# A fourth slot of high parts for a raw weight slot, and weights split three quads ahead

## The chip, the cores and the metric

The kernel runs on one core of one Trainium2 chip. The metric is the device time of one execution in microseconds, the median of several runs. All inputs stand in HBM, and the result is written back to HBM.

## The reference

The reference is a stack of four transformer layers over 256 tokens with a model width of 2048, all in float32: an even layer (neighbourhood attention, a gated delta rule in chunks, attention on a memory of 256 tokens), an odd layer (differential attention, memory attention), and two hybrid layers (latent attention, a spatial gating unit, gated linear attention, merged by sigmoid gates). Each layer has the same outline:

```python
h = rmsnorm(x, ln_g)
proj = h @ w_in                      # 2048 x 6680, 7168, 14416 and 14416 columns
...                                  # the branches, small matmuls of 128 x 128 and 128 x 256
return x + merged @ w_out            # 2048 x 2048
```

The weights are read once each: 504 blocks of up to 512 rows by 512 columns, 511 MB in all. The products with them are the bulk of the work.

## The kernel before

**Weights in quads.** `plan` cuts every weight matrix into chunks of up to 512 output columns, and every chunk into quads: four blocks of 128 rows (four k-steps), 1 MB at full width. 504 quads are worked off in one fixed order. TensorE needs each float32 weight as two fp32r parts, so a quad goes through four stations:

- SyncE (`sp_quad`, L317) starts the load of quad a into raw slot a % SLOTS. It first waits until TensorE has used quad a - SLOTS whole (L316).
- ScalarE (`act_split`, L330) copies the raw quad to its high part w_hi, in slot a % HI_SLOTS, in two halves. It waits for the load (L325), and for each half until TensorE has used that half of quad a - HI_SLOTS (L328).
- VectorE (`lo_half`, L340) subtracts: w_lo = raw - w_hi. It waits for the high half (L339). The low part is written over the raw quad: w_lo and raw are the same memory (L154).
- TensorE (`pe_fill`, L377 to L379) makes six matmuls for each k-step, 24 for a quad: high by high, low weight by high input, high weight by low input, for two blocks of 128 tokens.

**Sizes before.** SLOTS is 5, HI_SLOTS is 3, LEAD is 2. A slot takes 8 KB in each partition, raw or high.

**The order of the work.** Each engine has one instruction stream, written out by hand as an alternation of fills and visits. A fill of n on TensorE issues n k-steps. The same fill on ScalarE and VectorE (`act_fill` L393, `dve_fill` L404) splits quads: where the k-step at the head of a quad q stands in the stream, quads up to q + LEAD are split there. Since splits are in order, one quad is split at each such point, called a crossing below. Between the fills stand the visits, the small work of the branches: TensorE issues some small matmuls or transposes into a `tb` bank, ScalarE or VectorE takes the bank over, and TensorE uses the result one or two visits later. So whatever stands behind a split in the stream of ScalarE or VectorE waits until the split is done.

**The stretches.** The gated delta rule (`pe_dn_visit`, `act_dn_visit`, `dve_dn_visit`, 160 visits over 104 k-steps, 225 to 521 us), even attention (to 600 us), differential attention (`pe_df_visit`, 780 to 1000 us), latent attention (`pe_mla_visit`, 1320 to 1400 and 2275 to 2355 us) have visits that follow each other closely. In the gate and branch products of the hybrid layers (1660 to 2060 us and 2620 us to the end) there are fills almost alone.

**At the start** SyncE issues the loads of quads 0 to SLOTS - 1 among the pieces of x, then tables and the memory tokens, then the rest of the quads (L2740 to L2751).

Of the kernel before, what the change touches and what calls it, by code (L numbers as in the profile page):

```python
# [46 lines left out]
GLA_TAU = 16.0  # L47
ROPE_THETA = 10000.0

SLOTS = 5  # L50
HI_SLOTS = 3
LEAD = 2
LO_ENGINE = ('dve', 'dve')


# [73 lines left out]
def place_memory(k, nc, slab):  # L129
    at = [slab]  # L130

    def take(name, shape, dt, offset=None):
        size = int(np.prod(shape[1:])) * (2 if dt == BF16 else 4)
        if offset is None:
            offset = at[0]
            at[0] += (size + 31) // 32 * 32
        t = nc.alloc_sbuf_tensor_at(name, list(shape), dt, offset=offset)
        return t
# [13 lines left out]
    slots = at[0] = (at[0] + 63) // 64 * 64  # L152
    k.raw = take("raw", [128, SLOTS, 4, CW], F32)
    k.w_lo = take("w_lo", [128, SLOTS, 4, CW], F32R, slots)  # L154
    k.w_hi = take("w_hi", [128, HI_SLOTS, 4, CW], F32R)
    at[0] += 256
# [156 lines left out]
def sp_quad(k, sp, a):  # L313
    ch, j = k.quads[a]
    if a >= SLOTS:
        sp.wait_ge(k.half_used, 2 * (a - SLOTS) + 2)  # L316
    sp.dma_start(k.raw[:, a % SLOTS, :, :ch.width],  # L317
                 ch.w[:, ch.order[j], :, ch.col:ch.col + ch.width]).then_inc(k.raw_loaded[a % SLOTS], 16)


def act_split(k, act, upto):

    for a in range(k.split_at["act"], min(upto, len(k.quads))):
        width = k.quads[a][0].width
        act.wait_ge(k.raw_loaded[a % SLOTS], 16 * (a // SLOTS + 1))  # L325
        for half in range(2):
            if a >= HI_SLOTS:
                act.wait_ge(k.half_used, 2 * (a - HI_SLOTS) + half + 1)  # L328
            rows = slice(2 * half, 2 * half + 2)
            act.activation(k.w_hi[:, a % HI_SLOTS, rows, :width], k.raw[:, a % SLOTS, rows, :width],  # L330
                           ACT.Copy).then_inc(k.hi_ready, 1)
    k.split_at["act"] = max(k.split_at["act"], upto)


def lo_half(k, e, a, half, ready):
# [4 lines left out]
    e.tensor_tensor(k.w_lo[:, a % SLOTS, rows, :width], k.raw[:, a % SLOTS, rows, :width],  # L340
                    k.w_hi[:, a % HI_SLOTS, rows, :width].bitcast(F32), ALU.subtract).then_inc(ready, 1)

# [8 lines left out]
def dve_split(k, dve, upto):  # L351
    for a in range(k.split_at["dve"], min(upto, len(k.quads))):
        for half in range(2):
            if k.quads[a][0].lo[half] == "dve":
                lo_half(k, dve, a, half, k.lo_ready["dve"])
    k.split_at["dve"] = max(k.split_at["dve"], upto)


def pe_fill(k, pe, n):

    for at in range(k.fill_at["pe"], k.fill_at["pe"] + n):
# [10 lines left out]
        x_hi, x_lo = ch.x(kt)  # L372
        wh, wl = k.w_hi[:, a % HI_SLOTS, kk, :ch.width], k.w_lo[:, a % SLOTS, kk, :ch.width]
        for t in range(TILES):
# [10 lines left out]
def chunk_ended(k, at):  # L385

    ch, j = k.quads[at // 4]
    return ch if at % 4 == 3 and j == ch.nq - 1 else None


def act_fill(k, act, n):
    for at in range(k.fill_at["act"], k.fill_at["act"] + n):
        act_split(k, act, at // 4 + 1 + LEAD)  # L393
        ch = chunk_ended(k, at)
# [7 lines left out]
def dve_fill(k, dve, n):  # L402
    for at in range(k.fill_at["dve"], k.fill_at["dve"] + n):
        dve_split(k, dve, at // 4 + 1 + LEAD)  # L404
        ch = chunk_ended(k, at)
# [2466 lines left out]
```

## Time and profile before

| | us |
|---|---|
| median of 3 runs | 3067.97 (3066.21 to 3068.48) |
| profiled execution | 3065.94 |
| its span, first to last instruction | 3064.1 |
| TensorE matmuls busy | 3016.8 (98%) |
| VectorE busy | 1792.8 (59%) |
| ScalarE busy | 1530.3 (50%) |
| mean busy share of the DMA engines, weight queue | 50.8% |

Busy is the share of time in which an engine executes; TensorE's matmuls overlap, so that its busy time says only when it was not idle. Times in rows are microseconds from the start of the span unless they are marked ns. SPq is the DMA queue of SyncE: its rows are the issues of loads.

### The profile page before, as it was taken

Reading aid. Unit: us, or ns where it says so; the run is one execution under the profiler, and the core shown is the slowest. Engines: PE = TensorE matmul, PEld = TensorE weight load, DVE = VectorE, ACT = ScalarE, POOL = GpSimd, SP = SyncE. Lnnn points to the kernel's source line nnn. Section 1 sums busy time; section 2 is a strip of 40 time slices with the busy share of each in tenths; the row PEclk is TensorE's granted clock in tenths of the full one; section 3 lists DMA queues with packets and bytes.
Section 4 is the critical chain, followed back from the end, with each engine's and each line's share of the span. In section 5 each row is a group of like instructions: output and inputs, shape, how many; then the busy total and the mean of one; then the engine's idle time right before and its main releaser. Section 6 shows DMA issues by size and latency. Waiting matters only on the chain.

```text
span 3064.1 us, 36667 instructions
## 1 busy us (share of the span) xinstructions
PE 3016.8 (98%) x14964; PEld 2563.1 (84%) x14964; DVE 1792.8 (59%) x2308; ACT 1530.3 (50%) x2371; POOL 10.8 (0%) x10
## 2 busy tenths in 40 slices
PE   8999999999999999999999999999999999999999
PEld 7878888888888888888888888888989888888887
DVE  5776665555556555855755455555665666545554
ACT  6654435555556545545455444444555446444442
POOL 0000000100000000000000000000000000000000
PEclk9999999999999999999999999999999999999999
DMA  8553223466554556635545556555644544555654
GB/s 291 168 173 101 73 94 104 138 207 229 170 173 157 202 185 203 196 117 174 165 158 190 192 193 221 191 188 200 192 148 154 169 161 165 193 192 193 219 192 151
DMA packets 273431, 534.89 MB, mean 175 GB/s; under 512 B 8912, under 2 KB 50000, under 8 KB 271216
## 3 DMA queue, kind: packets, MB, share of 16 engines
q1 hardware_dynamic: 269552, 511.33, 50.8%
q10 hardware_dynamic: 3712, 21.23, 1.8%
q8 instruction: 118, 1.93, 0.2%
q14 instruction: 49, 0.40, 0.0%
HBM read 523.09 MB, written 9.44 MB: 174 GB/s over the span
## 4 chain that ended last, share of the span: by engine, by line
PE 87%; DVE 6%; ACT 4%; DVEq 2%; issue 1%; DMA 0%; ACTq 0%; SPq 0%
PE acc L377 26%; PE acc L379 26%; PE acc L378 25%; DVE w_lo L340 2%; PE tb L678 1%; ACT w_hi L330 1%; PE tb L882 1%; PE tb L2257 1%; PE tb L892 1%; PE tb L2132 1%; DVE c_out L779 0%; DVE stat L2084 0%; PE tb L2130 0%; DVE sq L2082 0%; PE tb L1151 0%
## 5 line engine op out<-in xcount | busy, mean ns | idle before, releaser
L340 DVE TENSOR_TENSOR w_lo<-raw,w_hi 128x1024 fp32r<-128x1024 f32 (+3 forms) x1008 | 1140.0, 1169 | 652.6 <-ACT w_hi L330 642.8
L330 ACT ACTIVATE w_hi<-raw 128x1024 fp32r<-128x1024 f32 (+3 forms) x1008 | 985.2, 1016 | 553.3 <-PE acc L379 524.8
L377 PE MATMUL acc<-w_hi,x_hi 128*128 128x512 f32 (+4 forms) x2880 | 1119.9, 389 | 7.0 <-DVE w_lo L340 7.0
L379 PE MATMUL acc<-w_hi,x_lo 128*128 128x512 f32 (+4 forms) x2880 | 1086.3, 377 | 0.0
L378 PE MATMUL acc<-w_lo,x_hi 128*128 128x512 f32 (+4 forms) x2880 | 1084.7, 377 | 0.0
L377 PEld LDWEIGHTS acc<-w_hi,x_hi 128*128 128x128 f32 x2880 | 543.4, 189 | 99.1 <-DVE w_lo L340 8.5
L379 PEld LDWEIGHTS acc<-w_hi,x_lo 128*128 128x128 f32 x2880 | 542.1, 188 | 93.0
L378 PEld LDWEIGHTS acc<-w_lo,x_hi 128*128 128x128 f32 x2880 | 543.7, 189 | 83.3
L377 PE MATMUL acc<-w_hi,mB_hi 128*128 128x512 f32 x256 | 100.6, 393 | 0.0
L379 PE MATMUL acc<-w_hi,mB_lo 128*128 128x512 f32 x256 | 99.8, 390 | 0.0
L378 PE MATMUL acc<-w_lo,mB_hi 128*128 128x512 f32 x256 | 99.6, 389 | 0.0
L440 ACT ACTIVATE gate<-acc,stat 128x512 f32<-128x512 f32 x48 | 30.4, 686 | 89.2 <-PE acc L379 89.2
L944 ACT ACTIVATE dn<-tb 128x384 f32<-128x384 f32 x48 | 23.5, 490 | 89.3 <-PE tb L882 89.0
L379 PEld LDWEIGHTS acc<-w_hi,mB_lo 128*128 128x128 f32 x256 | 48.1, 188 | 10.2
L378 PEld LDWEIGHTS acc<-w_lo,mB_hi 128*128 128x128 f32 x256 | 48.1, 188 | 9.8
L377 PEld LDWEIGHTS acc<-w_hi,mB_hi 128*128 128x128 f32 x256 | 48.1, 188 | 9.5
L377 PE MATMUL acc<-w_hi,mem_hi 128*128 128x512 f32 x128 | 52.4, 410 | 3.1 <-DVE w_lo L340 3.1
L377 PE MATMUL acc<-w_hi,yB_hi 128*128 128x512 f32 x128 | 50.8, 397 | 1.6 <-DVE yB_lo_na L699 1.4
L379 PE MATMUL acc<-w_hi,mem_lo 128*128 128x512 f32 x128 | 51.0, 398 | 0.0
L378 PE MATMUL acc<-w_lo,mem_hi 128*128 128x512 f32 x128 | 51.0, 398 | 0.0
L377 PE MATMUL acc<-w_hi,oB 128*128 128x512 f32 x128 | 50.8, 397 | 0.0
L377 PE MATMUL acc<-w_hi,yaT_hi 128*128 128x512 f32 x128 | 50.4, 394 | 0.0
(485 smaller groups left out, 3401.6 us busy)
## 6 DMA issues: line engine op xcount, KB each, us to landing
raw<-in_h_w_in SPq DMA_DIRECT2D x184, 1024.0 KB, 4.9
raw<-in_o_w_in SPq DMA_DIRECT2D x56, 1024.0 KB, 5.1
raw<-in_e_w_in SPq DMA_DIRECT2D x48, 1024.0 KB, 5.0
raw<-in_h_w_branch SPq DMA_DIRECT2D x48, 1024.0 KB, 5.0
raw<-in_h_w_out SPq DMA_DIRECT2D x32, 1024.0 KB, 5.0
raw<-in_h_w_in SPq DMA_DIRECT2D x40, 768.0 KB, 4.3
raw<-in_e_w_out SPq DMA_DIRECT2D x16, 1024.0 KB, 5.0
raw<-in_o_w_out SPq DMA_DIRECT2D x16, 1024.0 KB, 5.0
```

What stands on the lines that cost most here:

```text
L330: act.activation(k.w_hi[:, a % HI_SLOTS, rows, :width], k.raw[:, a % SLOTS, rows, :width], ACT.Copy).then_inc(k.hi_ready, 1)
L340: e.tensor_tensor(k.w_lo[:, a % SLOTS, rows, :width], k.raw[:, a % SLOTS, rows, :width], k.w_hi[:, a % HI_SLOTS, rows, :width].bitcast(F32 ...
L377: pe.matmul(out, x_hi[:, tok], wh, start=first, stop=False)
L378: pe.matmul(out, x_hi[:, tok], wl, start=False, stop=False)
L379: mm = pe.matmul(out, x_lo[:, tok], wh, start=False, stop=last)
L440: ins = act.activation(k.gate[:, n % 2, t, :], k.acc[ch.c % 2][t][:, :], ACT.Sigmoid, scale=k.stat[:, ch.rstd + t:ch.rstd + t + 1])
L678: mm = pe.transpose(k.tb[2 * (g % 2)][:, (2 * j + t) * 128:(2 * j + t + 1) * 128], src(j, t), k.ident)
L882: mm = pe.matmul(X[:, h, :], m.Am[:, h, :], m.T[:, h, :], start=True, stop=True)
L892: mm = pe.matmul(Y[:, h, :], m.U[:, h, :], m.Y[:, h, :], start=True, stop=True)
L944: ins = act.activation(m.Y[:, :, :], X, ACT.Copy)
L2132: mm = pe.matmul(out, k.h_rT[:, b, t, :], k.h_rT[:, b, 2:3 + t, :].rearrange("p b d -> p (b d)"), start=False, stop=True)
L2257: mm = pe.matmul(k.tb[2 * (level % 2) + s // 4][:, (s % 4) * 128:(s % 4) * 128 + 128], lhs, rhs, start=True, stop=True)
```

## The change

Three constants. One of the five raw slots is given up, and its 8 KB of each partition become a fourth slot of high parts; the total stays the same. The splits are made three quads ahead.

```diff
-SLOTS = 5
-HI_SLOTS = 3
-LEAD = 2
+SLOTS = 4
+HI_SLOTS = 4
+LEAD = 3
```

So the wait at L316 is for quad a - 4 instead of a - 5, the wait at L328 for quad a - 4 instead of a - 3, and at the crossing into quad q ScalarE and VectorE split quad q + 3 instead of q + 2. At the start, quad 4 is no longer loaded ahead of the tables and the memory tokens but behind them, when quad 0 has been used.

## Rows read from the trace of the kernel before

**Rows 1.** The page's busy time of each engine: us, share, instructions.

```profile
PE 3016.8 (98%) x14964; PEld 2563.1 (84%) x14964; DVE 1792.8 (59%) x2308; ACT 1530.3 (50%) x2371; POOL 10.8 (0%) x10
```

**Rows 2.** Waits of TensorE, whole span: us in total, times, longest.

```profile
PE acc L377 <- DVE w_lo L340: 10.1, 8, 3.1
...
PE tb L882 <- DVE dn L988: 4.2, 2, 2.1
PE tb L875 <- DVE dn L988: 2.1, 1, 2.1
```

**Rows 3.** Stretches: length, busy of PE, PEld, DVE, ACT, POOL; clock; DMA.

```profile
242.60:246.00 3.40, 3.40 (x11) 2.82 (x12) 3.33 (x7) 0.00 (x0) 0.00 (x0) 0.50 0.00 0
...
318.60:322.00 3.40, 3.40 (x24) 3.14 (x25) 2.38 (x4) 1.77 (x2) 0.00 (x0) 1.00 0.00 0
```

**Rows 4.** Timeline in the gate products: start, us, instruction, idle before.

```profile
1689.96 5.81 SPq L317 DMA_DIRECT2D raw<-in_h_w_branch  x2
...
1687.31 1.06 ACT L330 ACTIVATE w_hi<-raw 128x1024 fp32r<-128x1024 f32 x1 [1.72 <-PE acc L379]
1689.97 1.06 ACT L330 ACTIVATE w_hi<-raw 128x1024 fp32r<-128x1024 f32 x1 [1.60 <-PE acc L379]
```

**Rows 5.** Loads in the delta rule and narrow ones: KB, median us to landing.

```profile
raw<-in_e_w_in SPq DMA_DIRECT2D x24, 1024.0 KB, 5.0
...
raw<-in_h_w_in SPq DMA_DIRECT2D x40, 768.0 KB, 4.3
```

**Rows 6.** Timeline of one crossing in the delta rule, four engines.

```profile
302.28 10.55 SPq L317 DMA_DIRECT2D raw<-in_e_w_in  x2
...
303.70 2.00 ACT L330 ACTIVATE w_hi<-raw 128x1024 fp32r<-128x1024 f32 x2
...
304.79 2.36 DVE L340 TENSOR_TENSOR w_lo<-raw,w_hi 128x1024 fp32r<-128x1024 f32 x2 [4.39 <-ACT w_hi L330]
307.07 1.64 DVE L993 TENSOR_SCALAR dn<-tb,stat 128x128 f32<-128x128 f32 x6
...
308.15 0.83 PE L870 MATMUL tb<-dn,dn 128*128 128x128 f32 x6
```

**Rows 7.** Timeline of another crossing in the delta rule.

```profile
245.95 11.90 SPq L317 DMA_DIRECT2D raw<-in_e_w_in  x2
...
248.87 2.36 DVE L340 TENSOR_TENSOR w_lo<-raw,w_hi 128x1024 fp32r<-128x1024 f32 x2 [0.91 <-ACT w_hi L330]
...
251.75 0.94 PE L882 MATMUL tb<-dn,dn 128*128 128x128 f32 x6 [0.27 <-DVE dn L1020]
```

**Rows 8.** The low-part subtractions from 222 to 521 us: count, duration ns min/median/max.

```profile
L340 DVE TENSOR_TENSOR w_lo<-raw,w_hi x56: 681/1218/1226, 226.9 to 518.7; 128x1024 fp32r<-128x1024 f32 x48, 128x512 fp32r<-128x512 f32 x8
```

**Rows 9.** Timeline of a crossing in the differential attention.

```profile
826.87 6.71 SPq L317 DMA_DIRECT2D raw<-in_o_w_in  x2
...
829.90 0.68 DVE L1763 COPY o_qkT<-tb 128x512 f32<-128x512 f32 x1
...
833.03 1.24 PE L1705 MATMUL tb<-o_qkT 128*128 128x256 f32 x5
```

**Rows 10.** Timeline of a crossing in the latent attention.

```profile
1345.17 12.27 SPq L317 DMA_DIRECT2D raw<-in_h_w_in  x3
...
1347.54 1.83 DVE L340 TENSOR_TENSOR w_lo<-raw,w_hi 128x768 fp32r<-128x768 f32 x2 [3.72 <-ACT w_hi L330]
...
1349.53 0.61 DVE L2196 SCALAR_TENSOR_TENSOR z_a<-tb,stat,z_a 128x128 f32<-128x128 f32 x2
...
1352.00 0.27 PE L2122 MATMUL tb<-consts,mq 128*128 128x128 f32 x1
```

**Rows 11.** Timeline of the start: loads behind the tables, one split.

```profile
19.28 23.55 SPq L317 DMA_DIRECT2D raw<-in_e_w_in  x5
...
36.92 2.01 ACT L330 ACTIVATE w_hi<-raw 128x1024 fp32r<-128x1024 f32 x2 [2.69 <-DMA raw<-in_e_w_in]
```

**Rows 12.** Timeline of one wait of TensorE for a low part.

```profile
1283.63 0.44 PE L377 MATMUL acc<-w_hi,x_hi 128*128 128x384 f32 x1 [1.66 <-DVE w_lo L340]
```

## The prediction

> **What bounds the kernel now.** I read the page's busy times first: TensorE is busy 3016.8 us of a span of 3064.1 [rows 1], so it idles 47 us, and nothing can be won beyond that and what a slower clock costs. VectorE and ScalarE, at 59% and 50%, have time to spare on average; the question is only whether they are in time. So next the waits of TensorE by releaser: for weights it waits 10.1 us in 8 places, and the other entries are visits, small matmuls that wait for VectorE or ScalarE [rows 2]. Then the granted clock. It is 1.00 almost throughout, and falls to 0.50 for 6.8 us once and for 3.4 us four times before the last stores; a row for one such stretch is in [rows 3]. TensorE had stood still for 2.1 us or longer just before each of them; the standstill of 2.1 us ahead of the first row is the L875 entry [rows 2]. After the standstill of 2.06 us that ends at 318.6 the clock stayed at 1.00 [rows 3]. The half rate costs half of each stretch, 1.7 us for 3.4 us. Last, the timelines around single crossings, since the change moves nothing but what happens there.
>
> **What the change does to a crossing.** The three constants give no new instruction and drop none: 504 loads, 1008 copies, 1008 subtractions as before, at the same places in the streams, each for a quad one further on. What changes is two waits.
>
> The wait for the high slot is the same point in time as before: at the crossing into quad q, ScalarE splits q + 3 and waits for the use of q + 3 - 4 = q - 1; before, it split q + 2 and waited for q + 2 - 3 = q - 1. The wait for the load is new in effect. Before, quad q + 2 was loaded into the slot of q - 3, long free: in the gate products the second half's copy starts at 1689.97, 0.01 us after TensorE's end of a quad, which is the SPq issue at 1689.96 [rows 4]; the data lay there. After, quad q + 3 takes the slot of q - 1, so its load is issued just when TensorE ends q - 1, that is, at the crossing itself. A 1 MB load lands 5.0 us after its issue, one of 768 KB 4.3 us [rows 5]. So at every crossing ScalarE stands for up to 5.0 us for a load that has only begun, VectorE stands for ScalarE, and all visits behind that split in both streams stand with them. SyncE issues the same loads one quad later; nothing else is queued behind them on SPq in the steady part.
>
> **Where fills stand alone** this costs nothing. In the gate products a quad takes 5.44 us (two issues 5.81 us apart less the row's 0.37) [rows 4]. There the split of q + 3 ends 5.0 + 1.1 + 2.4 = 8.5 us after the end of q - 1, and TensorE wants it 16.3 us after it: 7.8 us to spare. And the weights do not come three quads ahead in any useful sense: before, their second halves were copied from 1689.97 on and ready some 2.3 us later, two quads (10.9 us) ahead of need less that, 8.6 us. The cover in time is about the same. I take 0 for these stretches; below nothing they cannot go, as TensorE does not wait there.
>
> **In the delta rule** the visits follow closely. At 302.28 TensorE ends a quad; ScalarE splits from 303.70, VectorE subtracts from 304.79 until 307.15, L993 follows at 307.07, and TensorE uses its result at 308.15, at once when it is there [rows 6]. After: landing at 307.28, split until 309.28, subtraction 308.4 to 310.8, so L993 and TensorE are 3.6 us late. At 245.95 it is the same with 3.2 us: subtraction until 254.4 instead of 251.2, and TensorE at 251.75 already waited 0.27 us for what follows it [rows 7]. The 56 subtractions are 28 quads [rows 8]; for the 27 whose crossing lies in the stretch, the same subtraction gives VectorE 2.0 to 6.0 us of delay, 3.6 in the mean. Cover is what TensorE has in hand before it wants the late result: nothing in the two examples, 1 to 2 us elsewhere; I take 0.7. Sum: 27 x (3.6 - 0.7) = 78 us. Bounds: 27 x 1.5 = 40 if cover is twice the guess and stalls merge; 27 x 3.6 = 97 with none. A gain is no bound here: in this stretch TensorE waits for no weights.
>
> **The clock in the delta rule.** About 20 of these 27 standstills would be over 2.1 us. Of the seven standstills of 2.0 us or more in the trace behind the first transposes, five were followed by half clock, so 20 x 5/7 x 1.7 = 24 us. Bounds 0 and 27 x 1.7 = 46.
>
> A rule of the Trainium skill stands beside this term. TensorE: Matmul & The Clock Gate, section "HAM oscillation", describes a kernel whose every K-tile waits for its load and then starts at half clock, each time. By it the term would be the upper bound, 46 us instead of 24.
>
> **The other visits.** Differential attention: at 826.87 a quad ends; with the load at 831.87 the split ends at 833.9 and the subtraction at 835.3; L1794 and the copy L1763 (ended 830.58) follow and end at 836.8, and TensorE wants them at 833.03 [rows 9], 3.75 us late. Each of the six heads has one place like it, three as bad, the others milder: 23 us. Latent attention: at 1345.17 a quad ends; landing 1349.5, subtraction until 1352.1 instead of 1349.37, so the result of the first L2196 comes at 1352.9 instead of 1350.1, and TensorE wants it at 1352.00 [rows 10]: 0.9 us. Some 34 crossings in two layers at 0.8: 28 us. Convolution and even attention, gone through alike: 11 us. Together 62 us, bounds 20 and 130, and half clock behind the longer ones, 10 us.
>
> **The start.** Quad 4, loaded early before, is now issued behind tables and memory tokens in the place of today's quad 5, whose load lands at 36.92 though SyncE issued it at 19.28 [rows 11]. Its low part would be ready near 40.2, and TensorE wants it at 36.8: 3 us.
>
> **What is gained.** The weight waits happen where VectorE or ScalarE is long at something else, as at 1283.63, behind an L340 that VectorE reached late [rows 12]. Splitting one quad earlier in the stream moves those splits by 4 to 5 us, more than the longest wait of 3.1 [rows 2], so all 10.1 us go, and with them the half clock behind the longest one, 6.8 us at half rate, 3.4 us. Together 13.5 us, the most that this change can win.
>
> DMA: Bandwidth & Descriptors of the Trainium skill, section "Rules for kernel authors", says to issue a load early and wait on its semaphore late. The change does the reverse, later issue and earlier wait; by that rule alone it should lose, as in the sum.
>
> **Sum.** 3065.9 + 78 + 24 + 62 + 10 + 3 - 13.5 = 3229 for the profiled execution; the median of the runs is 2 us above it, so 3231.
>
> **Rivals.**
> - Faster: the load wait is hidden, because ScalarE comes to the crossing 5 us or more after TensorE's end of the quad. Then only the gain is left: 3068 - 13.5 = 3054. It decides at an arrival 5.0 us behind the issue; the rows show 1.4 us [rows 6] and 0.01 us [rows 4]. Chance 0.05.
> - No change, 3068: the delays are there but every visit has cover, and the gain is eaten by the start and some late loads. It would need 3.6 us of cover in the delta rule; TensorE has none in [rows 6, 7]. Chance 0.04.
> - The change does not do what it says: the lead is still bound by TensorE's own use of the slots, as reckoned for the fills, and the delta rule has more cover than the two crossings show. Delta rule 40, others 20, no half clock, start 3, gain 13.5 at most: 3068 + 50 = 3118. Chance 0.16.
> - Much slower: cover is nowhere. Delta rule 97, half clock 46, others 130 with 30 of half clock, start 3, and the gain lost to new weight waits: 3068 + 306 = 3374. Chance 0.08.
>
> **How the numbers follow.** The forecast, 3231, has 0.67. The range from 3112 to 3340 leaves out the first two rivals and most of the last, some 0.17, and takes in the bounds of the delta rule, the clock and the other visits. A measurement of this kernel can tell about 0.2% (6 us) from no change: faster 0.05, same 0.04, slower 0.91.
>
> **What would show it.** In the profile after, ScalarE's idle time before L330 should be put down to raw loads rather than to TensorE: some hundreds of waits, most between 2 and 5 us. TensorE's weight wait should go from 10.1 us to near the start's 3. Its waits for visits should grow from 37 us to about 170, most between 225 and 521 us, with the half-clock stretches there going from three to some fifteen. The gate products should take the same time to within 1 us in 400. I am wrong if L330 waits for loads and the delta rule is no longer (cover), if weight waits grow in the gate products (loads too late), or if L330 does not wait for loads at all.

## The result and the profile after

The changed kernel takes 3275.55 us (median of 3 runs, 3273.62 to 3281.05) against 3067.97 us: a ratio of 1.0684, 95% interval 1.0668 to 1.0699. It is slower by 207.6 us. The forecast was 3231 us, in a range from 3112 to 3340: the direction and the mechanism were right, the size was 44.6 us short. The profiled execution is the one of 3273.62 us, with a span of 3271.8 us and a mean granted clock of 0.974; before, the span was 3064.1 us.

The page of the kernel after: busy time of each engine, the shares of the chain that ended last, and the two groups of the splits (busy us, mean ns of one, idle time before them and what ended most of it).

```profile
PE 3085.4 (94%) x14964; PEld 2610.5 (80%) x14964; DVE 1781.7 (54%) x2308; ACT 1511.9 (46%) x2371; POOL 8.8 (0%) x10
...
PE 78%; DMA 10%; DVE 6%; ACT 4%; DVEq 1%; issue 1%; SPq 0%; ACTq 0%
...
L340 DVE TENSOR_TENSOR w_lo<-raw,w_hi 128x1024 fp32r<-128x1024 f32 (+3 forms) x1008 | 1138.6, 1173 | 1274.7 <-ACT w_hi L330 1271.9
L330 ACT ACTIVATE w_hi<-raw 128x1024 fp32r<-128x1024 f32 (+3 forms) x1008 | 968.7, 1010 | 1358.8 <-DMA raw<-in_h_w_in 642.2
```

The counts of instructions are those of [rows 1]; TensorE is busy 94% of its span instead of 98%. The chain now runs through loads for 10% of the span, and ScalarE's idle time before L330 ends with a raw load. Waits of ScalarE in the kernel after, whole span (us in total, times, longest us):

```profile
ACT w_hi L330 <- DMA raw<-in_h_w_in: 642.2, 199, 9.3
ACT w_hi L330 <- DMA raw<-in_e_w_in: 165.2, 51, 11.0
ACT w_hi L330 <- DMA raw<-in_h_w_branch: 151.7, 48, 5.2
ACT w_hi L330 <- DMA raw<-in_o_w_in: 133.2, 41, 7.0
```

Waits of TensorE in the kernel after, whole span, in the same columns:

```profile
PE tb L882 <- DVE dn L1020: 18.7, 6, 4.3
PE tb L851 <- DVEq L971: 15.5, 4, 6.9
PE tb L2138 <- ACT h_prob L2161: 14.1, 6, 3.2
PE tb L1705 <- DVE o_qkT L1763: 14.1, 4, 3.7
...
PE tb L882 <- DVE dn L988: 11.3, 3, 5.4
...
PE acc L377 <- DVE w_lo L340: 6.4, 2, 3.8
...
PE acc L377 <- ACT mv L419: 5.3, 2, 2.8
...
PE tb L678 <- DVE yB_lo L699: 5.1, 1, 5.1
...
PE tb L2122 <- DVE z_a L2196: 1.9, 4, 0.5
```

L882 after L988, 4.2 us before [rows 2], is 11.3 us, and entries from 12 to 19 us have appeared above it, all for visits. The same crossing as in [rows 6], in the timeline of the kernel after (start, us, engine, instruction, and in brackets the idle time before it and what ended it):

```profile
346.07 0.37 SPq L317 DMA_DIRECT2D raw<-in_e_w_in  x1
...
351.28 2.00 ACT L330 ACTIVATE w_hi<-raw 128x1024 fp32r<-128x1024 f32 x2 [3.67 <-DMA raw<-in_e_w_in]
...
352.37 2.36 DVE L340 TENSOR_TENSOR w_lo<-raw,w_hi 128x1024 fp32r<-128x1024 f32 x2 [8.33 <-ACT w_hi L330]
354.65 1.64 DVE L993 TENSOR_SCALAR dn<-tb,stat 128x128 f32<-128x128 f32 x6
...
355.57 0.94 PE L870 MATMUL tb<-dn,dn 128*128 128x128 f32 x6 [3.46 <-DVE dn L993]
```

TensorE ends the quad at 346.07 and SyncE issues the load. The copy, which waits for it, begins 5.21 us later; the subtraction follows, then the visit's L993, and TensorE has stood 3.46 us for it. In [rows 6] the copy began 1.42 us after the issue and L870 followed with no idle time; the prediction said 3.6 us for this place.

Stretches of the kernel after: length, busy us of PE, PEld, DVE, ACT, POOL (with counts), granted clock, DMA share, GB/s. The first is the delta rule (quads 36 to 62), the second the odd layer's attention and what stands around it (quads 105 to 145), the third and fourth are single stretches at half clock.

```profile
235.70:620.90 385.20, 304.71 (x1765) 264.63 (x1763) 184.10 (x289) 134.82 (x230) 2.80 (x2) 0.90 0.23 73
892.90:1196.60 303.70, 277.86 (x1218) 227.43 (x1217) 151.44 (x190) 152.64 (x331) 0.00 (x0) 0.94 0.46 152
...
319.20:326.00 6.80, 5.80 (x19) 4.92 (x20) 3.06 (x4) 0.80 (x2) 0.00 (x0) 0.50 0.00 0
513.80:524.00 10.20, 7.43 (x34) 7.14 (x35) 6.23 (x13) 3.09 (x8) 0.00 (x0) 0.50 0.00 1
```

A clock of 0.90 over 385.2 us means 2 x 0.10 x 385.2 = 77 us at half rate (1.2 instead of 2.4 GHz), and 0.94 over 303.7 us means 36 us; the trace's own clock records give 78.5 and 34.1.

From the first matmul of the same quads to the next such point, the loss divides like this. Standstill is the sum of the gaps between TensorE's matmuls; a us at half clock counts as half a us lost.

| stretch (quads) | length before, after | more standstill | more at half clock |
|---|---|---|---|
| delta rule (36-62) | 290.6, 385.2 | 65.7 | 68.3 |
| odd layer (105-145) | 262.1, 303.6 | 25.3 | 34.1 |
| latent attention, both layers (197-215, 367-383) | 222.8, 248.3 | 16.2 | 17.0 |
| convolution and even attention (24-35, 63-79) | 185.1, 205.5 | 15.1 | 13.7 |
| even output and the next layer's start (80-104) | 145.7, 153.7 | 5.3 | 6.8 |
| first stretches of the two hybrid layers (170-196, 340-366) | 258.1, 273.1 | 9.5 | 10.2 |
| spatial gating units (234-252, 402-420) | 245.6, 242.3 | -2.2 | 0 |
| gate products (253-339, 421-502) | 931.1, 934.0 | 1.9 | 0 |
| whole span | 3064.1, 3271.8 | 139 | 148 |

139 + 148 / 2 = 213 us, against 207.7 us by the spans: the loss is standstill and half clock, and nothing of note beside them. The count is a little high, because half clock while TensorE stands costs nothing: in the row from 513.80 it is busy for 7.43 of the 10.20 us.

### The profile page after: what moved, and what is told of

It is laid out like the page before. It is cut to its first block, busy times and chain, and to the rows that moved or that the text cites. A ratio compares the mean times of both kernels' runs of the same rounds, so it can differ in the third digit from the quotient of the medians.

```text
span 3271.8 us, 36666 instructions
## 1 busy us (share of the span) xinstructions
PE 3085.4 (94%) x14964; PEld 2610.5 (80%) x14964; DVE 1781.7 (54%) x2308; ACT 1511.9 (46%) x2371; POOL 8.8 (0%) x10
## 4 chain that ended last, share of the span: by engine, by line
PE 78%; DMA 10%; DVE 6%; ACT 4%; DVEq 1%; issue 1%; SPq 0%; ACTq 0%
PE acc L377 23%; PE acc L379 23%; PE acc L378 23%; DMA raw<-in_e_w_in 4%; DVE w_lo L340 3%; ACT w_hi L330 3%; DMA raw<-in_h_w_in 2%; DMA raw<-in_o_w_in 1%; PE tb L678 1%; PE tb L2257 1%; PE tb L882 1%; PE tb L892 1%; PE tb L1705 1%; DMA raw<-in_h_w_ukv 1%; DMA raw<-in_o_w_mem_kv 0%
## 5 line engine op out<-in xcount | busy, mean ns | idle before, releaser
L340 DVE TENSOR_TENSOR w_lo<-raw,w_hi 128x1024 fp32r<-128x1024 f32 (+3 forms) x1008 | 1138.6, 1173 | 1274.7 <-ACT w_hi L330 1271.9
L330 ACT ACTIVATE w_hi<-raw 128x1024 fp32r<-128x1024 f32 (+3 forms) x1008 | 968.7, 1010 | 1358.8 <-DMA raw<-in_h_w_in 642.2
L377 PE MATMUL acc<-w_hi,x_hi 128*128 128x512 f32 (+4 forms) x2880 | 1134.4, 394 | 12.3 <-DVE w_lo L340 6.4
L379 PE MATMUL acc<-w_hi,x_lo 128*128 128x512 f32 (+4 forms) x2880 | 1098.7, 382 | 0.0
L378 PE MATMUL acc<-w_lo,x_hi 128*128 128x512 f32 (+4 forms) x2880 | 1097.3, 381 | 0.0
L377 PEld LDWEIGHTS acc<-w_hi,x_hi 128*128 128x128 f32 x2880 | 553.3, 192 | 104.9 <-DVE w_lo L340 8.0
L379 PEld LDWEIGHTS acc<-w_hi,x_lo 128*128 128x128 f32 x2880 | 551.0, 191 | 94.4
L378 PEld LDWEIGHTS acc<-w_lo,x_hi 128*128 128x128 f32 x2880 | 552.9, 192 | 84.8
L377 PE MATMUL acc<-w_hi,mB_hi 128*128 128x512 f32 x256 | 100.7, 394 | 1.5 <-DVE mB_lo L699 1.3
L882 PE MATMUL tb<-dn,dn 128*128 128x128 f32 x288 | 44.9, 297 | 29.9 <-DVE dn L1020 18.7
L882 PEld LDWEIGHTS tb<-dn,dn 128*128 128x128 f32 x288 | 41.9, 209 | 35.7 <-DVE dn L1020 21.0
L377 PEld LDWEIGHTS acc<-w_hi,mB_hi 128*128 128x128 f32 x256 | 48.1, 188 | 11.9 <-DVE w_lo L340 1.7
L379 PEld LDWEIGHTS acc<-w_hi,mB_lo 128*128 128x128 f32 x256 | 48.0, 188 | 10.1
L377 PE MATMUL acc<-w_hi,yB_hi 128*128 128x512 f32 x128 | 51.8, 404 | 2.8 <-DVE yB_lo_na L699 1.4
L377 PE MATMUL acc<-w_hi,mem_hi 128*128 128x512 f32 x128 | 52.6, 411 | 0.0
L377 PE MATMUL acc<-w_hi,oB 128*128 128x512 f32 x128 | 50.9, 397 | 0.2 <-DVE oB L699 0.2
```

Of the source, the lines that this page charges most:

```text
L377: pe.matmul(out, x_hi[:, tok], wh, start=first, stop=False)
L378: pe.matmul(out, x_hi[:, tok], wl, start=False, stop=False)
L379: mm = pe.matmul(out, x_lo[:, tok], wh, start=False, stop=last)
L882: mm = pe.matmul(X[:, h, :], m.Am[:, h, :], m.T[:, h, :], start=True, stop=True)
```

## Experiments

The theory (A): the loss is made at the crossings, because the load that ScalarE wants there is issued only when TensorE has ended the quad. The rivals: that the raw slot given up costs by itself (B), or that something else in the change does, the earlier split or the fourth high slot. Lines in some of these kernels are shifted by 2 to 4 against the kernel before.

**The slots without the lead.** The slots of the changed kernel, two quads ahead as before: the load wanted at a crossing is then one quad old.

```diff
 SLOTS = 4
 HI_SLOTS = 4
-LEAD = 3
+LEAD = 2
```

> Raw slots 4 and high slots 4 as in the changed kernel, but splits two quads ahead as before. Theory A (the loss is the wait at a crossing for a load issued at that same crossing): quad q + 2 is now loaded from the end of q - 2 on, a whole quad before the crossing into q where it is split; a load takes 5.0 us, a quad 5.4 us or more, so the wait is gone: 3060 to 3085 us, ScalarE's waits for raw loads under 100 us in all, half clock near the 20 us of before. Rival B (the loss is the raw slot given up, whatever the lead): 3200 us or more. Rival C (the loss is one quad more of copying ahead of the visits in the streams): about 3068, as A, but with loads waited for as rarely as before.

Measured: 3075.97 us against 3066.68 us of the kernel before beside it, a ratio of 1.0029 (1.0018 to 1.0040). The delta rule takes 288.9 us, 1.7 less than before the change. So giving up the slot costs 9 us, where the change cost 208, and B falls as the main cause. Waits of TensorE in the first 70 us, and the timeline of the split of quad 4 there:

```profile
PE acc L377 <- DVE w_lo L340: 2.5, 1, 2.5
```

```profile
34.18 2.01 ACT L330 ACTIVATE w_hi<-raw 128x1024 fp32r<-128x1024 f32 x2 [2.76 <-DMA raw<-in_e_w_in]
```

Here the late load of quad 4 costs 4.4 us (start to quad 8: 50.7 instead of 46.3 us), standstill with half clock behind it. TensorE's wait comes a quad later, at quad 5: VectorE is held up at quad 4 and begins quad 5's subtraction at 43.54 us, against 41.09 before. ScalarE's waits for raw loads were expected to be under 100 us in all; they are 560 us, so that missed. Two of the largest entries, whole span:

```profile
ACT w_hi L330 <- DMA raw<-in_h_w_in: 299.8, 108, 9.2
ACT w_hi L330 <- DMA raw<-in_h_w_branch: 105.0, 32, 3.7
```

Most of these waits are in the fills, where nobody waits for ScalarE: the gate products hold 355 us of them and take the same 931.1 us as before. What a wait for a load costs depends on what stands behind it, not on its length alone.

**Late load alone.** Slots and lead of the kernel before; only SyncE waits for the use of quad a - 3 instead of a - 5, so that the load wanted at a crossing is issued there.

```diff
-        sp.wait_ge(k.half_used, 2 * (a - SLOTS) + 2)
+        sp.wait_ge(k.half_used, 2 * (a - HI_SLOTS) + 2)
```

> The kernel before (5 raw slots, 3 high slots, two quads ahead), with one change: SyncE waits for the use of quad a - 3 instead of a - 5 ahead of the load of quad a, so that every load is issued at the crossing at which its quad is split. Theory A: the same delay at every crossing as in the changed kernel, so 3240 to 3300 us, with some 30 us of it from new weight waits, because the split that ends 8.5 us behind the crossing is wanted 10.9 us behind it instead of 16.3. Rival C (order of the splits, or the new places of the slots): 3068, since neither is touched.

Measured: 3300.65 us, a ratio of 1.0762 (1.0740 to 1.0783), at the upper end of the expected range and just over it. Stretches of this kernel (columns as above), the delta rule and the odd layer:

```profile
244.50:626.60 382.10, 304.58 (x1763) 264.46 (x1762) 183.91 (x289) 134.78 (x230) 2.76 (x2) 0.90 0.23 73
901.70:1203.00 301.30, 275.86 (x1218) 225.91 (x1216) 151.36 (x190) 151.69 (x327) 0.00 (x0) 0.95 0.46 153
```

382.1 and 301.3 us, beside 385.2 and 303.7 us after the change: the late load makes the whole loss, with five raw slots, three high slots and a lead of two. The rival that the earlier split or the fourth high slot costs falls with it as the main cause; one small place stays with it, TensorE's waits for mv (under *Missed* below). It is 25 us slower than the changed kernel still. Waits of TensorE in this kernel, whole span:

```profile
PE acc L377 <- DVE w_lo L340: 37.3, 22, 5.5
```

37.3 us beside 6.4 us in the changed kernel: with the load equally late, the fourth high slot and the split three quads ahead do save weight waits.

**Doses.** The changed kernel, with the split moved within the quad, on ScalarE and VectorE alike: half a quad, then a quarter, after the crossing instead of at it. The load is then 2.7 or 1.4 us old for quads of 5.44 us, and more where visits lie between.

```diff
-LEAD = 3
+LEAD = 2
...
-        act_split(k, act, at // 4 + 1 + LEAD)
+        act_split(k, act, (at + 2) // 4 + 1 + LEAD)    # half a quad; a quarter: at + 3
```

> Changed kernel with the split of quad q + 3 placed two k-steps behind the crossing into q instead of at it. Theory A: half a quad of TensorE time passes before the wait; in the delta rule half of 10.6 us, more than the 5.0 us of the load, so its stretch is back at 291 us within 15; in latent attention half of 5.9 us, which leaves 2 us of wait under 2 to 3 us of cover. 3055 to 3090 us. Rival B: 3200 or more.

Measured: 3100.58 us, 1.0113 (1.0096 to 1.0129). The delta rule, 292.2 us, is where it was expected; the total is 11 us over the expected range. Waits of TensorE in this kernel, whole span:

```profile
PE acc L377 <- DVE yB_lo L699: 9.5, 1, 9.5
...
PE tb L1144 <- ACT o_prob L1170: 6.1, 1, 6.1
...
PE acc L377 <- ACT mv L419: 5.1, 2, 2.9
```

These are single places. Quads 80 to 104 took 156.0 us instead of the 145.7 before the change, the odd layer 269.5 instead of 262.1, and the first stretches of the hybrid layers 273.2 instead of 258.1, as slow as after the change (273.1). A split moved by two k-steps helps on the whole. That it hurts where it lands before something urgent is read from these rows and was not tried apart.

> Changed kernel with the split of quad q + 3 placed one k-step behind the crossing into q. Theory A: a quarter of a quad, 2.6 us in the delta rule, comes off the mean delay of 3.6 us there: about 1 us is left, mostly under cover; the standstills stay under 2 us and the clock is held. 3080 to 3150 us. Rival B: 3200 or more. If the loss goes by steps and not with the wait, the result lies at 3275.

Measured: 3134.97 us, 1.0221 (1.0199 to 1.0244), with a delta rule of 309.8 us. The doses in order: 3276 us at the crossing, 3135 a quarter quad later, 3101 half a quad later, 3076 a whole quad later (the first experiment). Two thirds of the loss go with the first quarter. In the delta rule a quarter of a quad is about 2.7 us (290.6 us for 27 quads before), most of the mean delay of 3.3 us worked out below.

**Three quads ahead everywhere but in the delta rule.**

```diff
+def lead_at(q):
+    return 2 if 36 <= q < 63 else LEAD
...
-        act_split(k, act, at // 4 + 1 + LEAD)
+        act_split(k, act, at // 4 + 1 + lead_at(at // 4))
```

> Changed kernel (4 and 4 slots, three quads ahead), but two quads ahead for the crossings into quads 36 to 62, the delta rule. Theory A says that the loss is made place by place, at crossings with visits behind them: the delta rule goes from 385 us back to 290 within 6, every other stretch stays as in the changed kernel within 5: 3276 - 95 = 3180 us, 3165 to 3195. If the loss came from a state of the whole pipeline (load depth, a lag that builds up), the delta rule would keep a good part of it: over 3220.

Measured: 3180.17 us, 1.0369 (1.0348 to 1.0390). The delta rule takes 293.5 us, and every other stretch is within 3 us of the kernel after. So the stretches are priced independently: the delta rule is worth 95 us, 46% of the loss, as expected. Waits of ScalarE in this kernel, whole span:

```profile
ACT w_hi L330 <- DMA raw<-in_e_w_in: 64.3, 24, 10.0
```

64.3 us in 24 waits instead of 165.2 in 51: 27 crossings of the delta rule no longer wait for a load.

**Half loads.** The changed kernel with each quad loaded as two halves of 512 KB, each issued when TensorE has used its half of quad a - 4, and the splits made by halves too, six halves ahead.

```diff
-        sp.wait_ge(k.half_used, 2 * (a - SLOTS) + 2)
+    for half in range(2):
+        rows = slice(2 * half, 2 * half + 2)
+        if a >= SLOTS:
+            sp.wait_ge(k.half_used, 2 * (a - SLOTS) + half + 1)
...
-        act_split(k, act, at // 4 + 1 + LEAD)
+        act_split(k, act, at // 2 + 6 + 1)
```

> Changed kernel with slots, loads and splits handled by halves of a quad: each half is loaded when its own half slot is used (1008 loads of 512 KB), and at every half quad one half is split, six halves (three quads) ahead. The load of a half is issued half a quad before the point at which it is waited for, and lands some 3.7 us after issue (512 KB rows of before). Theory A: 1 us of wait in pure fills (3.7 less 2.7), none in the delta rule (half a quad is 5 us there), so the loss of three quads ahead goes almost whole with lead and slots unchanged: 3055 to 3095 us. Rival B or C (slots or order of the splits): 3200 or more.

Measured: 3074.06 us, 1.0025 (1.0015 to 1.0034), with the delta rule at 283.4 us, 7 less than before the change. From this kernel's page, the issues of half loads (count, KB each, median us to landing):

```profile
raw<-in_h_w_in SPq DMA_DIRECT2D x368, 512.0 KB, 3.7
```

And its waits of ScalarE, whole span:

```profile
ACT w_hi L333 <- DMA raw<-in_h_w_in: 480.1, 304, 6.8
```

ScalarE still waits for loads, 480 us in this entry alone. But a half split that waits keeps VectorE for one subtraction less, and the load is shorter: 3.7 us instead of 5.0. What stays over the kernel before is in two places: quads 80 to 104 at 153.8 us, the odd layer at 267.0. (The stretches are those of the profiled execution, the fastest of the ten, 3068.89 us.)

**Half splits in the kernel before.** That last result could come from the half splits alone. So: slots and whole loads of the kernel before, splits by halves, four halves ahead (the same distance as two quads), and five.

```diff
-        act_split(k, act, at // 4 + 1 + LEAD)
+        act_split(k, act, at // 2 + 4 + 1)    # the second kernel: + 5 + 1
```

> Kernel before (5 and 3 slots, loads of whole quads, two quads ahead), but each half of a quad is split at its own half-quad point of the streams. No load is waited for. If what stands behind a crossing is what matters, then halving the block that the split itself makes (2.0 us of ScalarE, 2.4 of VectorE) takes part of the 15 us of standstill in the delta rule and of its half clock: 3050 to 3066 us. If blocks that short are covered, 3067.

Measured: 3059.86 us, 0.9978 (0.9969 to 0.9987). Stretch of this kernel, the delta rule:

```profile
225.30:506.70 281.40, 269.77 (x1764) 239.31 (x1762) 182.67 (x287) 131.92 (x228) 1.87 (x2) 1.00 0.31 100
```

281.4 us instead of 290.6, at full clock. Timeline of the crossing that answers to [rows 6] (L330 and L340 stand alone, L993 is L991 here):

```profile
303.80 0.37 SPq L317 DMA_DIRECT2D raw<-in_e_w_in  x1
...
305.22 1.06 ACT L330 ACTIVATE w_hi<-raw 128x1024 fp32r<-128x1024 f32 x1
...
306.31 1.23 DVE L340 TENSOR_TENSOR w_lo<-raw,w_hi 128x1024 fp32r<-128x1024 f32 x1 [3.26 <-ACT w_hi L330]
307.45 0.86 DVE L991 TENSOR_SCALAR dn<-tb,stat 128x128 f32<-128x128 f32 x3
...
309.81 1.04 ACT L330 ACTIVATE w_hi<-raw 128x1024 fp32r<-128x1024 f32 x1
```

One copy and one subtraction stand at the crossing, the second pair comes two k-steps later: the visit's L993, which began 4.79 us after the issue [rows 6], begins 3.65 us after it here.

> As half_splits_lead2, but five halves (two and a half quads) ahead, which the three high slots allow: the half slot was used just at that point. Besides the smaller blocks, the weight waits of 10 us should go, since each split stands half a quad earlier and no load is waited for (its quad was issued two quads earlier): 3040 to 3062 us. If the earlier place of the splits itself costs, as rival C has it, over 3080.

Measured: 3056.29 us, 0.9967 (0.9954 to 0.9980): faster than both kernels, by 10 us than the one before. Waits of TensorE in this kernel, whole span:

```profile
PE acc L375 <- DVE w_lo L340: 6.5, 4, 2.4
```

Weight waits fall from 10.1 to 6.5 us, and each spatial gating unit takes 121.1 us instead of 122.8, as in the changed kernel. This is the small gain that the longer lead was good for, without a load at the crossing. Five raw slots with four high slots were not tried.

## Why the prediction was right or wrong

- **The wait for the load: right.** It was to be new in effect and up to 5.0 us long; it is 5.21 us from issue to split in the crossing shown. *Late load alone* makes all of the loss, and *the slots without the lead* almost none.
- **Standstill in the delta rule: 78 us forecast, 65.7 measured.** The delay was right where it was worked out (3.6 us forecast, 3.46 of standstill there). Over the 27 crossings the subtraction ended 3.3 us later in the mean than before, counted from TensorE's end of the quad, where 3.6 was forecast. 65.7 / 27 is 2.4 us of standstill at a crossing, so TensorE has 0.9 us in hand in the mean, not 0.7. As a sign, TensorE's waits were to grow from 37 to about 170 us, most of them in the delta rule: all standstill grew from 36.4 to 175.3 us, but 80.5 us of it, under half, stand there.
- **The clock: the term that failed.** Forecast: 24 us in the delta rule and 10 elsewhere, less 3.4 gained, 31 net. Measured without the last stores: 20 us at half clock before, 171 after, so 75 us lost if each us costs half. That is an upper value. Of the 171 us, 27.5 lie inside standstills (1.1 of the 20 before), where the clock costs nothing; without them 62 us are lost, and the spans leave 69 beside the 139 of standstill. So this term was 31 to 38 us too small, most of the miss; the errors of the others cancel to some 6 us (139 of standstill, 133 forecast). In the delta rule the number of stretches was right, three before and 16 after where "some fifteen" were forecast, and their price nearly. I priced each at 3.4 us, as four of the five in the kernel before. After, they last 3.4, 6.8 and once 10.2 us, 78 us for 16, so 4.9 in the mean, of which 0.9 inside standstills: 27 to 34 us instead of 24. Elsewhere the number failed. There are 17 stretches of 5.4 us in the mean against two before, so 35 to 41 us lost, where 10 less 3.4 were forecast; at 1.7 us each, 10 us pay for six. By the rule of the Trainium skill cited in the prediction (TensorE: Matmul & The Clock Gate, "HAM oscillation") the delta rule's term would have been 46 us; the trace's 27 to 34 lies between that and mine.
- **The other visits: 62 us of standstill forecast, 56.6 measured** (25.3 odd layer, 16.2 latent attention, 15.1 convolution and even attention; forecast 23, 28 and 11). In the odd layer the place of [rows 9] came as worked out; the wait was to be 3.75 us long. In the kernel after:

```profile
968.51 2.47 PE L1705 MATMUL tb<-o_qkT 128*128 128x256 f32 x5 [3.60 <-DVE o_qkT L1763]
```

  It is 3.60 us. With its clock the odd layer lost 41.5 us, against 23 and a share of the 10. In latent attention the path was wrong: 28 us were put behind VectorE's L2196, at some 34 crossings, and 1.9 us came there. 14.1 us stand in six places behind ScalarE's h_prob (L2161), which I had not worked out; both rows are among TensorE's waits above. That the sum of the three came near is in part luck.
- **Missed: turns and first stretches.** Quads 80 to 104 and the first stretches of the hybrid layers lost 5.3 + 9.5 us of standstill that no term held. The waits behind it, L678 after yB_lo and L377 after mv L419, stand in the rows of TensorE's waits above. The first is a low part handed over late, because ScalarE and then VectorE stood at a crossing: ScalarE's copy there waits 6.79 us for its load. The second, 5.3 us, is not the late load's: *late load alone* has no such wait, while the kernel three quads ahead everywhere but in the delta rule and both doses have it, some 5 us each. There the split one quad earlier in ScalarE's stream is itself the likely cause, which was not tried apart. I had gone through the visits, and not through what fills themselves want of ScalarE.
- **The start: 3 us forecast, 0.4 measured** (start to quad 8). In the kernel after:

```profile
35.10 2.01 ACT L330 ACTIVATE w_hi<-raw 128x1024 fp32r<-128x1024 f32 x2 [2.53 <-DMA raw<-in_e_w_in]
```

  I took the landing of quad 5's load for that of quad 4's; it came at 35.10, not 36.92 [rows 11], and the low part was there in time.
- **The gain: 13.5 us forecast, little of it came.** The old weight waits went [rows 12], but two new ones of 3.8 and 2.6 us came in the hybrid layers' first stretches, so 10.1 became 6.4 us. The gating units took 3.3 us less in all. The 3.4 us of clock behind the longest wait cannot be told apart among the new half-clock stretches.
- **Fills alone: 0 forecast**, 2.9 us more in 931 measured, of which 1.9 is standstill: 1.2 in 400, right in kind and just over the 1 us in 400 that I gave.
- **The rivals.** The no-change case needed cover, and the faster case a late ScalarE, that the rows did not show, and neither is there. The "much slower" case had the clock nearest (46 and 30 us; measured at most 34 and 41) and the standstill far too high.

The rule that loads be issued early and waited for late (Trainium skill, DMA: Bandwidth & Descriptors, "Rules for kernel authors") holds here in the doses: 3276, 3135, 3101 and 3076 us as the load grows older. Who pays is seen in the rows: TensorE, at the crossings with visits behind them, while the fills of the gate products lose 2.9 us in 931.

## What to carry to other kernels

Work out a prefetch in two distances, from the issue of a load to its wait, and from the wait to the use; moving a slot from one to the other is no gain when the first goes to zero, and whatever stands in order behind the wait pays for it. When pieces of a pipeline are interleaved with urgent small work, cut them smaller before making the pipeline longer: half splits, five halves ahead, won 10 us with the same memory, where the fourth slot lost 208. Where a change makes many short standstills, count the half-clock stretches behind all of them, and not only in the part of the kernel that suffers most.

## What was not expected of the hardware

The clock lost more than was priced from the rows of before. There, one stretch of 6.8 us and four of 3.4 us followed standstills of 2.1 to 3.3 us. After, 33 stretches followed standstills of 2.1 to 6.9 us. In the delta rule those behind 5.4 us or more lasted 6.8 us or longer (four of four), those behind less mostly 3.4 us (ten of twelve). In the odd layer, standstills of 3.1 to 3.7 us were followed by 6.8 us four times of four. So length goes only loosely with the standstill ahead.

It goes better with the moment at which the clock fell. By the trace's clock records of the kernel after, 15 of the 16 stretches of 6.8 us or more began while TensorE still stood, 0.7 to 3.2 us before its next matmul; the 17 of 3.4 us began 0.4 us before it at the earliest, most of them behind it. The exception is the stretch from 319.2, which began 0.3 us before the next matmul and holds a further standstill of 0.6 us. The kernel before agrees: 0.8 us ahead for its stretch of 6.8 us, 0.2 us at most for the four others. So part of what a longer stretch adds falls into the standstill and costs nothing. Why the clock falls sooner or later was not shown.

A load of half the size lands in 3.7 us instead of 5.0.
